# Key and value caches of layer 0 loaded per head in four parts instead of one

**Profiler page.** How to read it: one execution, slowest core, us unless ns; L and a number is a source line. 1 busy time by engine, 2 the same in 40 slices (tenths; PEclk the granted TensorE clock), 3 DMA queues, 4 the chain that set the end, 5 groups by cost and what they waited for, 6 DMA issues and landing times.

```text
span 2039.5 us, 44123 instructions; the slowest of 8 cores (2013.6 to 2039.5 us)
## 1 busy us (share of the span) xinstructions
PE 1867.9 (92%) x15840; PEld 1041.5 (51%) x15840; DVE 788.9 (39%) x1598; ACT 850.4 (42%) x1267; POOL 690.6 (34%) x975
## 2 busy tenths in 40 slices
PE   3978889998886999999999988999979999999998
PEld 1556666666652444444444445666634444444444
DVE  3944445545534311121113645666644111211134
ACT  2646767667662411112123436666734112111233
POOL 3754445445440332425343400111102335243321
PEclk9989999999998999999999999999979999999999
DMA  8325766565467250503114653465486404012012
GB/s 199 68 48 93 112 110 112 102 110 98 87 118 128 55 83 1 83 1 54 30 51 74 89 104 59 81 90 87 88 128 109 83 1 83 1 29 55 1 73 104
DMA packets 243539, 157.05 MB, mean 77 GB/s; under 512 B 169728, under 2 KB 213248, under 8 KB 241152
## 3 DMA queue, kind: packets, MB, share of 16 engines
q0 software_dynamic: 61104, 75.83, 24.8%
q1 hardware_dynamic: 182224, 78.40, 17.2%
HBM read 166.82 MB, written 31.98 MB: 97 GB/s over the span
## 4 chain that ended last, share of the span: by engine, by line
PE 75%; DMA 7%; issue 3%; ACT 3%; DVE 3%; POOL 1%; SPq 1%; DVEq 0%; ACTq 0%; POOLq 0%
PE pss L1343 23%; PE pso L1325 23%; PE pss L1186 5%; PE pso L800 4%; PE pso L731 4%; PE pss L760 3%; DMA av<-VST 3%; PE pso L1051 3%; PE pso L519 3%; PE pso L1044 3%; PE pss L1098 2%; ACT PT L712 2%; PE pso L1130 1%; DMA A<-xn 1%; ACT PT L996 1%
## 5 line engine op out<-in xcount | busy, mean ns | idle before, releaser
L1246 POOL TENSOR_TENSOR H<-RL 128x512 bf16<-128x512 f32 (+1 forms) x320 | 291.8, 913 | 654.8 <-ACT RL L1269 651.9
L1305 DVE TENSOR_TENSOR h<-pss,h 128x1024 f32<-128x1024 f32 x136 | 166.5, 1224 | 724.9 <-PE pss L1343 724.9
L1269 ACT ACTIVATE RL<-pso 128x512 f32<-128x512 f32 (+1 forms) x320 | 170.2, 533 | 638.6 <-PE pso L1325 626.8
L712 ACT ACTIVATE PT<-pss 128x1024 bf16<-128x1024 f32 (+2 forms) x312 | 287.4, 969 | 41.8 <-PE pss L760 23.4
L1325 PE MATMUL pso<-A,W1a 128*128 128x512 bf16 (+1 forms) x1280 | 238.2, 347 | 4.2 <-DVE h L1194 4.2
L1325 PE MATMUL pso<-A,W1b 128*128 128x512 bf16 (+1 forms) x1280 | 238.9, 347 | 3.2 <-ACT RL L1269 3.2
L1343 PE MATMUL pss<-W2a,H 128*128 128x512 bf16 x1088 | 238.1, 379 | 0.0
L1343 PE MATMUL pss<-W2b,H 128*128 128x512 bf16 x1088 | 237.8, 379 | 0.0
L800 PE MATMUL pso<-Vx,PT 128*128 128x129 bf16 x2176 | 179.3, 226 | 20.6 <-ACT OC L704 19.5
L731 PE MATMUL pso<-W,A 128*128 128x256 bf16 x1088 | 175.5, 282 | 12.7 <-DVE VST L647 10.7
L996 ACT ACTIVATE PT<-pss 128x768 bf16<-128x768 f32 (+2 forms) x184 | 154.8, 866 | 73.1 <-DVE pss L926 28.4
(11 more groups left out here) (139 smaller groups left out, 2092.1 us busy)
## 6 DMA issues: line engine op xcount, KB each, us to landing
h<-x SPq DMA_DIRECT2D x17, 512.0 KB, 14.7
y<-ys SPq DMA_DIRECT2D x17, 512.0 KB, 2.6
CV<-cavx POOLq DMA_DIRECT2D x8, 1032.0 KB, 15.3
ak<-KST SPq DMA_DIRECT2D x64, 128.0 KB, 2.3
av<-VST SPq DMA_DIRECT2D x64, 128.0 KB, 2.5
CK<-cakt POOLq DMA_DIRECT2D x8, 1024.0 KB, 10.6
W1a<-w_ff POOLq DMA_DIRECT2D x16, 512.0 KB, 13.5
W2a<-w_ff POOLq DMA_DIRECT2D x16, 512.0 KB, 19.5
```

The source lines that it names most:

```text
L712: e.activation(out=PT[g % 3][:, :, 0:n], in_=PS_S[g % 2][:, :, 0:n], func=AF.Exp, scale=0.125).then_inc(*exp_done.up())
L1246: e.tensor_tensor(H1[i % 2][:, fc, 0:n], RL[fc % 2][:, 0:n], RL[fc % 2][:, 0:n], ALU.mult).then_inc(*h1_done.up())
L1269: e.activation(out=RL[fc % 2][:, 0:n], in_=obank(fc % 4)[:, 0:n], func=AF.Relu).then_inc(*relu_done.up())
L1305: e.tensor_tensor(h[:, t, :], PS_S[t % 2][:].rearrange("p a n -> p (a n)"), h[:, t, :], ALU.add).then_inc(*h_done.up())
```

**Old kernel.**

| what | value |
|---|---|
| time, median of 3 runs | 2153.5 us (2040.0 to 2291.62) |
| profiled execution, its own time | 2040.99 us |
| span of its slowest core | 2039.5 us (cores: 2013.6 to 2039.5) |
| TensorE matmul busy | 1867.9 us, 92% |
| VectorE, ScalarE, GpSimd busy | 39%, 42%, 34% |
| software queue (GpSimd's loads) | 75.83 MB, 24.8% of 16 DMA engines' span |
| hardware queue (SyncE's and others) | 78.40 MB, 17.2% |
| CK load, CV load | 8 of 1024 KB and 8 of 1032 KB; median 10.6 us and 15.3 us to landing |
| stores of KST, of VST | 64 each of 128 KB; median 2.3 us and 2.5 us to landing |

**Computes.**

```python
# layer 0, sample streams (32 streams of 32 frames; 4 streams on each core)
k_all = jnp.concatenate([cache_a_k[l].reshape(nb, past, A_HEADS, 2, HEAD_DIM), k], axis=1)
v_all = jnp.concatenate([cache_a_v[l], v], axis=1)
o = diff_attn_full(q, k_all, v_all, lam)

def diff_weights(q, k, lam, mask):
    s = jnp.einsum("bqhcd,bkhcd->bhcqk", q, k).astype(jnp.float32) * (HEAD_DIM ** -0.5)
    if mask is not None:
        s = jnp.where(mask, s, NEG_INF)
    p = jax.nn.softmax(s, axis=-1)
    return p[:, :, 0] - lam * p[:, :, 1]

def diff_attn_full(q, k, v, lam):
    p = diff_weights(q, k, lam, None)
    return jnp.einsum("bhqk,bkhe->bqhe", p.astype(v.dtype), v)
```

**Modification.** Each head's load becomes four pairs of loads, one per sample stream, issued at steps 2, 8, 14 and 20 of the head that reads them. Only the first waits for the head before to be finished. TensorE waits for all four before either cache step.

```diff
-                def load_cache(u):
-                    if u:
+                def load_cache(u, x):
+
+                    if u and x == 0:
                         e.wait_ge(pv_done.sem, pv_done.at(A0_NS * u))
-                    e.dma_start(out=CK[:], in_=cakt_d[u]).then_inc(*ck_in[0].up())
-                    e.dma_start(out=CV[:], in_=cavx_d[u]).then_inc(*cv_in[0].up())
+                    e.dma_start(out=CK[:, x, :], in_=cakt_d[u][:, x, :]).then_inc(*ck_in[0].up())
+                    e.dma_start(out=CV[:, x, :, :], in_=cavx_d[u][:, x, :, :]).then_inc(*cv_in[0].up())
...
-                    if g == 2:
-                        load_cache(0)
-                    for f in A0_DONE[g - 1]:
-                        if f % 9 == 8 and f // 9 + 1 < 8:
-                            load_cache(f // 9 + 1)
+                    if 0 <= g < A0_G and g % A0_NS in (2, 8, 14, 20):
+                        load_cache(g // A0_NS, g % A0_NS // 6)
...
-                        e.wait_ge(ck_in[0].sem, ck_in[0].at(u + 1))
+                        e.wait_ge(ck_in[0].sem, ck_in[0].at(4 * u + 4))
...
-                        e.wait_ge(cv_in[0].sem, cv_in[0].at(u + 1))
+                        e.wait_ge(cv_in[0].sem, cv_in[0].at(4 * u + 4))
```

**Forecast.** TensorE sets the pace in layer 0's attention. 37 us idle plus 16 us of lower clock make 53; four fifths, 43 us, off 2041 gives 1998 us, range 1970 to 2045.

**Effect.** Run time went down by 0.75%.

The changed kernel took 2031.68 us (median of 10 runs, 2025.35 to 2295.55), the kernel before 2046.18 us in the same comparison. The ratio, with executions in which a die ran disturbed left out, is 0.9925, 95% interval 0.9906 to 0.9943: faster by 0.75%, about 15 us. That is inside the predicted range, but a third of the 43 us that were forecast.

The account below looks back on a forecast made before the run.

Parts of the forecast that it names:

- the 43 us that were forecast: Layer 0's attention: about four fifths of the 53 us to be had, taking the kernel from 2041 to 1998 us.
- The 53 us that the prediction counted: Layer 0's attention: 37 us of TensorE idle time plus 16 us of lower clock, of which four fifths were expected back.
- The mechanism: Layer 0's attention, once per head: the 2 MB load delays VST and KST stores; VectorE and GpSimd wait, so TensorE idles.
- the term of 37 us of removable idle time: TensorE in layer 0's attention: idle 56 us of 480; the quiet rate leaves 19, so 37 can be had.
- one quiet stretch: Layer 0's attention: TensorE busy 31.70 of 33 us at clock 1.00; its idle rate, 1.3 in 33, was taken as unavoidable.
- The clock term, 16 us: Layer 0's attention: the lower clock costs about 2 us more per head, 16 us in all.
- two stretches at 0.93 and 0.92: Layer 0's attention: TensorE idle 5.7 of 24 us and 6.8 of 27 us, at clocks 0.93 and 0.92.
- "A head" was multiplied by eight: Layer 0's attention: the disturbance comes once per head; its clock cost of about 2 us per head makes 16.
- "Nearly all of these waits should go": VST and KST store waits, 34.7 us on VectorE and 29.8 on GpSimd: stores land in some 6 us, with roughly 9 allowed.
- The feared other side: Attention: less efficient parts stall key transposes and stores, 2 us each, 64 in all: 2052 us; chance of slower 0.06.

**Why the prediction was right in kind and wrong in size.**

The main cause of the measured outcome: the load in one piece cost the attention of layer 0 only 16.9 us, and spreading it gave back 12.2 of them. With 7 of 8 loads left out, the attention took 445.8 us on the mean of the cores, against 462.7 with the load in one piece and 450.5 with the four parts. The 4.7 us that the parts still cost are not to be seen in the kernel's time: 2029.71 us without the loads, 2031.68 with the parts. The 53 us that the prediction counted were not the load's: 37 us of TensorE's idle time and 16 us of lower clock.

- **The mechanism was right.** The prediction said that a store of VST stands behind the load, VectorE stops for the buffer, and TensorE stops behind VectorE. TensorE's waits that end in a store or a key transpose fell from 13.5 to 3.0 us on the mean of the cores. With the same four pieces issued together at step 2 they were 18.1 us and the time 2049.75 us, so the spreading removed them. On the arbitration the Trainium skill, "DMA: Bandwidth & Descriptors", section "Queues, rings and completion order", states that each DMA engine takes turns between the queues that it has work for. No run here shows the turns themselves, only what a small store pays beside a large load: up to 17.3 us to land with the load in one piece, up to 12.3 us with it spread. In effect the store stood behind the load: of 399 stores and transposes that were issued in the kernel before while a load of the value cache had over 2.5 us to go, none landed before that load.

- **The step that failed was the term of 37 us of removable idle time.** It took TensorE's whole idle time in the attention, 56 us on core 3, less the rate of one quiet stretch, and charged the rest to the load. TensorE's waits for stores and key transposes, the ones that lead back to a transfer, were 17.8 us on that core and 13.5 on the mean of all eight. In the remainder stood a second wait that comes once in most heads, within some 10 us of the head's start, and so inside the very stretches that were read as the load's: TensorE waits for ScalarE to copy a finished block out, and ScalarE for VectorE to free one of two OC buffers. It was 19.5 us in the kernel before, 17.2 us in the changed one, and 17.2 us with the loads left out. Of the 5.7 us idle in the stretch from 198 to 222 us, the wait list of TensorE alone has 2.5 us behind VST and 2.2 us behind OC:

```profile
PE pso L731 <- DVE VST L647: 2.5, 1, 2.5
PE pso L800 <- ACT OC L704: 2.2, 1, 2.2
```

  With a third OC buffer, and the loads spread as in the change, this wait was 1.6 us, the attention 429.2 us and the kernel 2007.51 us. That is close to the 1998 us of the prediction, but by a change other than the one that was judged. The third buffer with the load left in one piece was not tried, so what the spreading is worth once this wait is gone is not shown.

- **The clock term, 16 us, was charged to the load as well.** The prediction took about 2 us for each of eight heads from two stretches at 0.93 and 0.92. The clock falls to 1.2 GHz behind the OC wait just as behind a store: in the changed kernel on core 3 it did so for 3.4 us from 307.1 us on, at the end of the 2.96 us wait for OC. In the kernel before, the fall that made the 0.93 of the stretch from 198 to 222 us, 3.4 us from 206.1 us on, also came at the end of an OC wait, and 23.9 of core 3's 44.4 us at 1.2 GHz began during such a wait or within 1.5 us of its end; 10.2 us began during a wait for a key transpose or for VST. Time at 1.2 GHz in the attention was 40.9 us per core before, 31.0 after, 24.6 without the loads, and 9.6 with three OC buffers. If work there takes twice as long, half of that time is lost, so by this estimate the change won back (40.9 - 31.0) / 2 = 5 us.

- **"A head" was multiplied by eight, and the load hurt mainly in three.** The prediction counted the cost once per head; the two disturbed stretches that were read lie in heads 1 and 2. On the mean of the cores, heads 0 to 2 became 14.0 us shorter and the five others 1.8 us longer. In head 1 of the kernel before, on core 3, VST was filled at 200.1, 206.1 and, after a wait of 8.3 us, 220.8 us, around a load at 202.5. In head 4 it was filled at 379.4, 389.8 and 397.6 us around a load at 379.4; the plan leaves a pause there, VectorE waited 1.4 us, and TensorE not at all for VST. That it is the spacing of the pairs that spares the later heads is read from these times and was not tried by a run of its own.

- **"Nearly all of these waits should go" was wrong for VectorE, and mattered little.** The prediction had a store landing in some 6 us beside a quarter of the load, less than the roughly 9 us that two buffers leave. The stores landed in up to 12.3 us, and VectorE still waited 32.3 us for its stores on core 1 (34.7 before on core 3), in 15 waits up to 4.7 us in place of 9 up to 8.8. TensorE's share of it went from 10.7 to 1.4 us (6.7 to 1.8 on the mean of the cores): most of these shorter waits ended before TensorE needed what they held up.

- **The feared other side came only in small.** The prediction's way to a slower kernel was that four loads a head stall TensorE by 2 us each, 64 us in all. What came is 1.8 us more in heads 3 to 7 together, on the mean of the cores, and stalls of the score matmuls that the profile gives no cause for (3.3 us once in head 4 on core 1; 2.2 us per core on the mean; none in the kernel before, and none without the loads). GpSimd's busy time rose by some 26 us (core 0: 235.56 to 261.21 of 480 us), and leaving the loads out did not make the kernel faster.

What stays open is why the attention's 4.7 us less without the loads are not seen in the total. On the mean of the cores the output projection behind it takes 1.9 us of them back and the stages after that about as much, so that the whole is 1.5 us shorter; why they do is not shown.

**What to carry to other kernels.**

Before idle time is charged to a suspect, ask the wait list of the engine that sets the pace, stretch by stretch, what ended each gap: a large wait of a helper engine (34.7 us on VectorE) may be a small one there (10.7 us), and a second cause may sit in the same place in every round. A run that leaves the suspect out (here 7 of its 8 loads) shows about the most that a rearrangement of it can give while the other waits stay as they are, here 14 to 17 us of a supposed 53. Where a large load and small stores share the DMA engines, spreading the load over the steps is what helped here; cutting it into pieces that were still issued together did not.

**What the runs showed of the hardware.**

A small transfer issued while a large load is under way landed behind it. In the kernel before, the traces of all eight cores have 399 stores and transposes of the SyncE queue that were issued while a 1032 KB load of the value cache on the other queue had over 2.5 us to go. Not one landed before the load; they landed 0.2 to 4.8 us after it. With the four parts spread it was 12 of 774 that landed before a load under way, with the parts issued together 76 of 488. So what a store paid went mostly by when the load ahead of it ended, and a smaller load ends sooner: 7.4 us at the median for a quarter, 15.3 for the whole.

The smaller pieces cost the DMA engines more time for the same bytes. Packets, MB and share of 16 engines of the software queue from 125 to 605 us on core 3, kernel before:

```profile
q0 software_dynamic: 15872, 22.09, 31.6%
```

and with the four parts issued together at step 2:

```profile
q0 software_dynamic: 22751, 22.06, 36.2%
```

Per MB that is 480 x 0.316 / 22.09 = 6.9 us before and 480 x 0.362 / 22.06 = 7.9 us in parts. In the changed kernel it was 7.7 us on core 3 (41.2% for 25.69 MB) and 9.0 us on core 1 (43.4% for 23.10 MB), where the window holds more of the MLP's first weights. On core 1 a part of it is not due to smaller pieces: the packets of the weights W, which the change leaves as they were, took 78 ns each in place of 45. What this engine time cost in waits is not shown apart from the rest.

A wait of TensorE of 2 to 3 us costs more than itself. With the third OC buffer, on the mean of the cores, the waits for OC fell by 15.8 us and the waits for VST rose by 4.3, which leaves 11.5 us; the attention fell by 21.3. The time at 1.2 GHz went from 31.0 to 9.6 us per core with it, and half of that difference, 10.7 us, makes up for the rest within 1 us.
